# The Strassen part of the second MLP product: who makes the block sums and the low parts, in what pieces, and where the last combinations stand

## What was changed

The four weight sums S1 to S4 and the weight-side low parts of P5, P3 and P6 are computed by VectorE. GpSimd keeps the weight-side low parts of P1, P2, P7 and P4, each in four pieces of 512 columns instead of one instruction of 2048. The sums of both sides count on one semaphore, and VectorE takes at most one block sum or low part ahead of each of the four pairs of PSUM additions of a product (`work`), where before two or so stood together behind the second pair. ScalarE makes the hidden high part ahead of the weight high part for P1, P2, P3, P7 and P4. Of the last combinations, two per step are moved behind the first eight "last" tiles (`closing`), the others are moved to the stages of P6 and P7, and three small buffers of the final norm get other addresses.

```diff
@@ gpsimd @@
-            def a_low(q, n):
-                pool.wait_ge(s_dah, q + 1)
-                nc.gpsimd.tensor_tensor(ao_lo[q % 2][:, :, :], a_q[n][:, :, :], ao_hi[q % 2][:, :, :].bitcast(F),
-                                        ALU.subtract).then_inc(s_dal, 1)
-
-            def a_sum(dst, x, y, op):
-                nc.gpsimd.tensor_tensor(a_q[dst][:, :, :], a_q[x][:, :, :], a_q[y][:, :, :], op).then_inc(s_das, 1)
...
-                a_sum("a21", "a21", "a22", ALU.add)
-                a_low(q0 + 2, "a21")
...
+                for q, n in ((7 * sg, "a11"), (7 * sg + 1, "a12"), (7 * sg + 5, "a11"), (7 * sg + 6, "a22")):
+                    pool.wait_ge(s_dah, q + 1)
+                    for k in range(KH):
+                        nc.gpsimd.tensor_tensor(ao_lo[q % 2][:, k, :], a_q[n][:, k, :], ao_hi[q % 2][:, k, :].bitcast(F),
+                                                ALU.subtract).then_inc(s_plow if k == KH - 1 else s_wpart, 1)
@@ scalar @@
+                if name in ("P1", "P2", "P3", "P7", "P4"):
+                    values_high()
+                    weights_high()
                 else:
+                    weights_high()
+                    values_high()
@@ vector @@
+            def low(q, side):
...
+                nc.vector.tensor_tensor(dst[:, :, :], src[:, :, :], hi[:, :, :].bitcast(F), ALU.subtract).then_inc(s_dlow, 1)
+
+            def block_sum(sg, n):
...
+                for w in {"T1": (), "S1": (), "S2": (lowed(sg, "aP5"), summed(sg, "S1")),
+                          "S4": (summed(sg, "S2"), pool_lowed(sg, "P2")), "T2": (lowed(sg, "bP3"), summed(sg, "T1")),
+                          "S3": (summed(sg, "S2"), pool_lowed(sg, "P1")), "T3": (summed(sg, "T2"), lowed(sg, "bP1")),
+                          "T4": (summed(sg, "T2"), lowed(sg, "bP2"))}[n]:
+                    dve.wait_ge(*w)
+                part = a_q if n[0] == "S" else b_q
+                nc.vector.tensor_tensor(part[dst][:, :, :], part[x][:, :, :], part[y][:, :, :], op).then_inc(s_dsum, 1)
...
+            work = {"P1": ("T1", "bP2", "S1"), "P2": ("aP5", "bP5", "S2", "S4"), "P5": ("bP3", "T2", "aP3", "S3"),
+                    "P3": ("T3", "aP6", "bP6", "T4"), "P6": ("bP7",), "P7": ("bP4",), "P4": ("bP1",)}
...
                 for i in range(MP):
-                    if tail and name == "P4":
-                        combine_parts("P7", "P7", "P6", ALU.add, i)
-                        combine_parts("P4", "P4", "P7", ALU.add, i, combined[0])
-                        dve.wait_ge(s_cf, combined[0])
+                    job = jobs[i] if i < len(jobs) else None
+                    if job in D_SUMS:
+                        block_sum(sg, job)
+                    elif job and q + 1 < NQ:
+                        low(q + 1, job[0])
                     product_add(q, i)
+                    if tail and name == "P6":
+                        combine_parts("P2", "P2", "P1", ALU.add, i)
...
+            def closing(q):
+
+                i, n = q % MP, combined[0]
+                if q < MP:
+                    combine_parts("P7", "P7", "P6", ALU.add, i)
+                    combine_parts("P4", "P4", "P7", ALU.add, i, n + 1)
+                else:
+                    combine_parts("P3", "P3", "P6", ALU.add, i, n)
+                    combine_parts("P5", "P7", "P5", ALU.subtract, i, n)
...
                 nc.vector.tensor_tensor(v, ps[:, 0:w], v, ALU.add).then_inc(freeof(("last", q)), 1)
+                if q < 2 * MP:
+                    closing(q)
```

More of the change, by code:

```diff
@@ L75, in hymba_pool_dsa_step @@
     MP = KC // 2
-    NCF = 8 * MP
+    D_SUMS = {n: i + 1 for i, n in enumerate(("T1", "S1", "S2", "S4", "T2", "S3", "T3", "T4"))}
+    D_LOWS = {n: i + 1 for i, n in enumerate(("bP1", "bP2", "aP5", "bP5", "bP3", "aP3", "aP6", "bP6", "bP7", "bP4"))}
+    P_LOWS = {"P1": 1, "P2": 2, "P7": 3, "P4": 4}
     in_cols = ([QI0, QI0 + P, KI0] + [U0 + P * c for c in range(C4)] + [V0 + P * c for c in range(C4)]
@@ L238, in hymba_pool_dsa_step @@
         assert (NT - 1) * D * 4 <= 4 * AQ
-        ysrow = at("ysrow", A_V + 4 * HS, [NS, D], F)
+        ysrow = at("ysrow", A_V + 2 * HS + 4 * AQ, [NS, D], F)
         assert D * 4 <= 3 * HT * 4 and A_V + 4 * HS + 3 * HT * 4 <= A_W
@@ L250, in hymba_pool_dsa_step @@
         ygT = at("ygT", A_X + 2 * BQ, [P, KC, T], F)
-        ysqt = at("ysqt", A_W + 2 * WB, [P, 2, TG[0][1]], F)
-        ysq = at("ysq", A_W + 4 * WB, [P, NT * P], F)
+        ysqt = at("ysqt", A_V + 2 * HS + 4 * AQ + D * 4, [P, 2, TG[0][1]], F)
+        ysq = at("ysq", A_W + 9 * SB, [P, NT * P], F)
+        assert 2 * HS + 4 * AQ + D * 4 + 2 * TG[0][1] * 4 <= A_W - A_V and 9 * SB + NT * P * 4 <= 6 * WB
         act_high = (N_FF + 2, N_FF + 3, N_FF + FG + 1,)
@@ L521, in hymba_pool_dsa_step, with summed, lowed, pool_lowed @@
         Q_LOADED = 16 * NPG
-        s_das, s_dah, s_dal = sem("down_weight_sums"), sem("down_weight_high"), sem("down_weight_low")
-        s_dbs, s_dbh, s_dbl = sem("down_hidden_sums"), sem("down_hidden_high"), sem("down_hidden_low")
+        s_dsum = sem("down_block_sums")
+        s_dah, s_dbh = sem("down_weight_high"), sem("down_hidden_high")
+        s_plow, s_dlow = sem("down_low_by_gpsimd"), sem("down_low_by_vector")
+        def summed(sg, n):
+            return s_dsum, len(D_SUMS) * sg + D_SUMS[n]
+        def lowed(sg, n):
+            return s_dlow, len(D_LOWS) * sg + D_LOWS[n]
+        def pool_lowed(sg, n):
+            return s_plow, len(P_LOWS) * sg + P_LOWS[n]
         s_cf = sem("down_combined")
@@ L725, in _ @@
             for sg in range(1, SG):
-                q0 = 7 * (sg - 1)
                 stored_upto(FG + 2 * KH * (sg + 1))
-                sp.wait_ge(s_dbs, 4 * (sg - 1) + 2)
+                sp.wait_ge(*summed(sg - 1, "T2"))
                 b_load(sg, "b12")
-                sp.wait_ge(s_dal, q0 + 4)
+                sp.wait_ge(*lowed(sg - 1, "aP3"))
                 a_load(sg, "a12")
-                sp.wait_ge(s_dal, q0 + 5)
-                sp.wait_ge(s_das, 4 * (sg - 1) + 4)
+                sp.wait_ge(*lowed(sg - 1, "aP6"))
                 a_load(sg, "a21")
-                sp.wait_ge(s_dbl, q0 + 5)
-                sp.wait_ge(s_dbs, 4 * (sg - 1) + 4)
+                sp.wait_ge(*summed(sg - 1, "T4"))
+                sp.wait_ge(*lowed(sg - 1, "bP6"))
                 b_load(sg, "b22")
-                sp.wait_ge(s_dal, q0 + 6)
+                sp.wait_ge(*pool_lowed(sg - 1, "P7"))
                 a_load(sg, "a11")
-                sp.wait_ge(s_dbl, q0 + 6)
+                sp.wait_ge(*lowed(sg - 1, "bP7"))
                 b_load(sg, "b11")
-                sp.wait_ge(s_dbl, q0 + 7)
+                sp.wait_ge(*lowed(sg - 1, "bP4"))
                 b_load(sg, "b21")
-                sp.wait_ge(s_dal, q0 + 7)
+                sp.wait_ge(*pool_lowed(sg - 1, "P4"))
                 a_load(sg, "a22")
-            q0 = 7 * (SG - 1)
             stored_upto(DFF // P)
-            sp.wait_ge(s_dbs, 4 * (SG - 1) + 2)
+            sp.wait_ge(*summed(SG - 1, "T2"))
             hidden_in(hlast, DFF // P - FG, 0, s_hd[2])
-            sp.wait_ge(s_dal, q0 + 4)
+            sp.wait_ge(*lowed(SG - 1, "aP3"))
             for i in range(2):
                 sp.dma_start(wl_raw[i][:, :].rearrange("p (k n) -> p k n", k=FG), wf2[NG - 1, i]).then_inc(s_lw, 16)
-            sp.wait_ge(s_dal, q0 + 5)
-            sp.wait_ge(s_das, 4 * (SG - 1) + 4)
+            sp.wait_ge(*lowed(SG - 1, "aP6"))
             for i in range(2, FG):
                 sp.dma_start(wl_raw[i][:, :].rearrange("p (k n) -> p k n", k=FG), wf2[NG - 1, i]).then_inc(s_lw, 16)
-            sp.wait_ge(s_dbl, q0 + 5)
-            sp.wait_ge(s_dbs, 4 * (SG - 1) + 4)
+            sp.wait_ge(*summed(SG - 1, "T4"))
+            sp.wait_ge(*lowed(SG - 1, "bP6"))
             hidden_in(hlast, DFF // P - FG, 2, s_hd[3])
@@ L1049, in _ @@
                 ff_split(block_no(N_FF + FG + i), last, low)
-            def a_low(q, n):
-                pool.wait_ge(s_dah, q + 1)
-                nc.gpsimd.tensor_tensor(ao_lo[q % 2][:, :, :], a_q[n][:, :, :], ao_hi[q % 2][:, :, :].bitcast(F),
-                                        ALU.subtract).then_inc(s_dal, 1)
-            def a_sum(dst, x, y, op):
-                nc.gpsimd.tensor_tensor(a_q[dst][:, :, :], a_q[x][:, :, :], a_q[y][:, :, :], op).then_inc(s_das, 1)
-            for sg in range(SG):
[L1060 to L1064, removed]
-                a_sum("a21", "a21", "a22", ALU.add)
-                a_low(q0 + 2, "a21")
[L1067 to L1076, removed]
+            for sg in range(SG):
+                for q, n in ((7 * sg, "a11"), (7 * sg + 1, "a12"), (7 * sg + 5, "a11"), (7 * sg + 6, "a22")):
[3 more added lines that the diff above has]
+                                                ALU.subtract).then_inc(s_plow if k == KH - 1 else s_wpart, 1)
             for i in range(FG):
@@ L1080, in _ @@
                                         ALU.subtract).then_inc(s_wlo, 1)
```

(86 more changed lines are left out.)

## What the kernel has to compute

```python
D_MODEL = 1024; SEQ = 1024; DEC_BATCH = 8; DEC_SEQ = 4; D_FF = 4 * D_MODEL

def finish_layer(x, pool_out, attn_out, w_out, ln2, w_ff1, w_ff2):
    h = x + jnp.einsum('bte,ed->btd', jnp.concatenate([pool_out, attn_out], axis=-1), w_out)
    a = jnp.square(jax.nn.relu(jnp.einsum('btd,df->btf', rmsnorm(h, ln2), w_ff1)))
    return h + jnp.einsum('btf,fd->btd', a, w_ff2)

y_prompt = rmsnorm(yp, ln_f)
y_sample = rmsnorm(ys, ln_f)
```

## Baseline

| what | value |
|---|---|
| time, median of 3 (lowest, highest) | 1367.07 us (1362.38, 1369.3) |
| the profiled execution: time, span | 1365.83 us, 1363.9 us |
| TensorE matmul busy | 1287.0 us (94%) |
| VectorE busy | 832.2 us (61%) |
| GpSimd busy | 654.5 us (48%) |
| ScalarE busy | 593.2 us (43%) |
| mean granted TensorE clock | 0.98 |

### Its profile

One profiled execution on the slowest core, in us unless ns is written; L12 is line 12 of the kernel. 1 busy time (PEld: TensorE's weight loads), 2 busy tenths in 40 slices (PEclk: granted clock), 3 DMA queues, 4 the chain that ended last, 5 costly groups with the idle time before them and its releaser, 6 DMA issues.

```text
span 1363.9 us, 25942 instructions
## 1 busy us (share of the span) xinstructions
PE 1287.0 (94%) x10008; PEld 1190.0 (87%) x10008; DVE 832.2 (61%) x1678; ACT 593.2 (43%) x1099; POOL 654.5 (48%) x588
## 2 busy tenths in 40 slices
PE   5999999999998999999999999999979998986898
PEld 5859999995666899789999999999979998986798
DVE  6368997669874222148634334335578677598955
ACT  6445888638765223236443333334112323321334
POOL 5434984433312113121567667675448477385500
PEclk9999999999999999999999999999999998997899
DMA  6430124210011866871333233233801502402003
GB/s 191 94 85 16 48 55 126 82 29 1 2 32 56 301 207 202 287 236 36 115 117 112 90 115 116 89 111 143 297 1 42 210 1 94 158 1 94 32 1 127
DMA packets 140288, 141.72 MB, mean 104 GB/s; under 512 B 20888, under 2 KB 98840, under 8 KB 140159
## 3 DMA queue, kind: packets, MB, share of 16 engines
q1 hardware_dynamic: 121669, 116.31, 26.7%
q10 hardware_dynamic: 17842, 21.94, 4.5%
q0 software_dynamic: 656, 1.84, 0.6%
HBM read 111.87 MB, written 26.50 MB: 101 GB/s over the span
## 4 chain that ended last, share of the span: by engine, by line
PE 67%; DVE 13%; POOL 5%; issue 3%; ACT 2%; DMA 0%; SPq 0%; DVEq 0%; ACTq 0%; POOLq 0%
PE bank L2350 60%; POOL a L1057 3%; PE bank L2541 3%; DVE bo_lo L2177 3%; DVE b L2185 2%; PE bank L2640 2%; POOL ao_lo L1053 2%; DVE acc L2200 2%; DVE junk L1813 1%; DVE P_sum L2200 1%; PE bank L2595 1%; ACT sjunk L1226 1%; PE bank L2398 1%; ACT ao_hi L1536 1%; DVE acc L2216 1%
## 5 line engine op out<-in xcount | busy, mean ns | idle before, releaser
L2350 PE MATMUL bank<-bo_hi,ao_hi 128*128 128x264 f32 x672 | 196.8, 293 | 39.3 <-DVE bo_lo L2177 39.3
L2350 PE MATMUL bank<-bo_lo,ao_hi 128*128 128x264 f32 x672 | 195.1, 290 | 0.0
L2350 PE MATMUL bank<-bo_hi,ao_lo 128*128 128x264 f32 x672 | 195.0, 290 | 0.0
L777 POOL TENSOR_TENSOR w_hi<-w_raw,zero 128x256 fp32r<-128x256 f32 x108 | 68.2, 632 | 205.8 <-PE bank L2350 187.7
L2350 PEld LDWEIGHTS bank<-bo_hi,ao_hi 128*128 128x128 f32 x672 | 131.2, 195 | 40.8 <-DVE bo_lo L2177 40.8
L1053 POOL TENSOR_TENSOR ao_lo<-a,ao_hi 128x2048 fp32r<-128x2048 f32 x21 | 104.8, 4990 | 109.6 <-ACT ao_hi L1536 109.6
L2350 PE MATMUL bank<-xn_hi,w_hi 128*128 128x384 f32 (+1 forms) x456 | 150.6, 330 | 0.0
L2350 PE MATMUL bank<-xn_lo,w_hi 128*128 128x384 f32 (+1 forms) x456 | 147.3, 323 | 0.0
L2350 PE MATMUL bank<-xn_hi,w_lo 128*128 128x384 f32 (+1 forms) x456 | 146.9, 322 | 0.0
L2350 PEld LDWEIGHTS bank<-bo_lo,ao_hi 128*128 128x128 f32 x672 | 131.2, 195 | 0.0
L2350 PEld LDWEIGHTS bank<-bo_hi,ao_lo 128*128 128x128 f32 x672 | 131.1, 195 | 0.0
(11 more groups left out here) (322 smaller groups left out, 3565.4 us busy)
## 6 DMA issues: line engine op xcount, KB each, us to landing
page<-in_cache_k_dram SPq DMA_DIRECT2D x64, 256.0 KB, 3.6
page<-in_cache_v_dram SPq DMA_DIRECT2D x64, 256.0 KB, 3.4
hidden_dram<-stg ACTq DMA_DIRECT2D x56, 264.0 KB, 2.0
b<-hidden_dram SPq DMA_DIRECT2D x12, 1056.0 KB, 6.8
a<-in_w_ff_dram SPq DMA_DIRECT2D x12, 1024.0 KB, 8.6
w_raw<-in_w_ff_dram SPq DMA_DIRECT2D x22, 512.0 KB, 5.0
w_raw<-in_w_in_dram SPq DMA_DIRECT2D x18, 512.0 KB, 3.6
wr<-in_w_ff_dram SPq DMA_DIRECT2D x14, 512.0 KB, 4.6
```

What stands on the lines that cost most here:

```text
L777: nc.gpsimd.tensor_tensor(w_hi[n % 2][:, c], w_raw[n % 2][:, c], zero_w[:, 0:WP], ALU.add).then_inc(s_whi, 1)
L2350: return nc.tensor.matmul(out, lhsT, rhs, start=start, stop=stop)
```

## Measured

Change in run time: -2.6%.

With the change the kernel takes 1329.47 us (median of 4, 1327.2 to 1332.83), before it 1365.69 us (median of 4, 1362.38 to 1369.3): a ratio of 0.9736, 95% interval 0.970 to 0.9772, so 36.2 us faster. The time lies inside the predicted range, 7.5 us above the predicted value.

The account below looks back on a forecast made before the run. TensorE was taken as the bound: matmuls at full clock need 246 of 300 us, leaving 54 us of waits and lower clock; less 8 us that stay, 46 us gained. Predicted 1322 us, range 1313 to 1338.

Parts of the forecast that it names:

- Step 1: Strassen groups: TensorE waits 39.3 us in seven waits for VectorE's hidden low parts, late because of GpSimd's long sums and low parts.
- Step 2: VectorE and GpSimd hold a common access for a whole instruction: a VectorE sum takes 2.35 us alone, 6.59 beside GpSimd.
- Step 3: Groups, 1001 to 1301 us: matmuls need 246 of 300 us, 54 are waits and lower clock; VectorE nearly fills three products.
- Step 4: At P2, some 1 us per group stays, as GpSimd's weight low part shares the access with three VectorE jobs (3 us).
- Step 5: At the last tiles, 2 us stay ahead for the last low part, and 1 us because moved combinations make VectorE lag.
- VectorE's lag: At the last tiles, 1 us stays because the moved combinations, 16 of about 0.7 us, make VectorE late.
- The moved combinations: At the last tiles, 16 combinations of about 0.7 us make VectorE lag, a cost of 1 us.
- the tight products: The three products of seven that VectorE's four jobs and eight PSUM additions fill about to the end; 1 to 2 us stay.
- The rival on the other side: P2, P5 and P3: VectorE some 6 us late, nine times, clock falls, about 1375 us; slower by over 0.5% given 0.02.

## Afterwards

### Why the prediction came out right, and which of its terms did not

**The main cause.** The kernel became 36.2 us faster (1365.69 to 1329.47 us) because TensorE stands far less in the Strassen groups waiting for operand parts that VectorE and GpSimd made late: its idle time up to the last four blocks fell from 42.4 to 12.8 us, and matmul time from 256.7 to 247.0 us with the clock (granted 0.93 before, 0.99 after). Over half of the gain comes from one move, the four weight sums of each group from GpSimd to VectorE: with only these put back on GpSimd the ratio went from 0.9736 to 0.9882, 20 us back (19.1 us in the traces from the first Strassen matmul on). The rest has other causes. The longest wait of the first group, 8.93 us ahead of P2, stood behind four combinations that took 11.39 us beside GpSimd; it fell to 1.64 us with the sums on GpSimd and the rest of the change in place, and stayed at 8.92 us with only the last combinations moved. And moving the last combinations in the kernel before, with nothing else changed, gave a ratio of 0.9869, 13 to 18 us, much of it from waits of the last group that the other parts of the change also remove. The sums alone, the pieces alone and ScalarE's new order alone weren't run.

**Step 1: TensorE waits for hidden low parts, late because GpSimd's sums and VectorE's work hold each other up.** This held, but it was part of the mechanism. In the kernel before, middle group, ScalarE and then GpSimd:

```profile
1127.47 1.92 ACT L1536 ACTIVATE ao_hi<-a 128x2048 fp32r<-128x2048 f32 x1 [13.98 <-POOL a L1057]
1129.30 1.95 ACT L1541 ACTIVATE bo_hi<-b 128x2112 fp32r<-128x2112 f32 x1
```

```profile
1116.15 11.23 POOL L1057 TENSOR_TENSOR a<-a,a 128x2048 f32<-128x2048 f32 x2
1129.47 4.54 POOL L1053 TENSOR_TENSOR ao_lo<-a,ao_hi 128x2048 fp32r<-128x2048 f32 x1 [2.09 <-ACT ao_hi L1536]
```

ScalarE stood for 13.98 us in front of S4, and the hidden high part of P3, whose input was ready, stood in line behind that weight high part. Only then came VectorE's low part, at 1131.28 us, 4.96 us long beside GpSimd's. Of the 5.40 us that TensorE waited (to 1136.29 us) the hold explains 2.6 (4.96 against 2.35 us), and the late start behind the sum the rest. How much of the rest ScalarE's new order would have saved without moving the sums is open: GpSimd's weight low part ended at 1134.01 us, so at most 2.3 us of this wait (an estimate from these rows). The waits were named "for VectorE's hidden low part", and a wait's releaser is only the last link. With the sums on GpSimd in pieces of 512 columns VectorE was nearly free (2.98 us instead of 6.29 for the low part of P5), and the ratio was still 0.9848, as TensorE now waited 5.6 us in each group for the chain of sums.

**Step 2: the two engines hold a common access for a whole instruction.** This held. VectorE's 2112-column instruction takes 2.35 us alone, 6.29 beside sums of 4.6 us, and 2.6 to 3.1 beside pieces of 1.3 us. The Trainium skill, page "SBUF — State Buffer", section "SBUF: two separate sides", says that a GpSimd instruction that reads SBUF and a VectorE instruction with two SBUF inputs share a port pair as an exclusive lock: the one that starts first has it for the whole instruction, and the other is blocked. These rows agree with it. VectorE's additions out of PSUM, with one SBUF input, stay at 0.43 us beside GpSimd.

**Step 3: of 300 us in the groups 246 are matmuls at the upper clock and at most 54 can be gained, and VectorE, with four jobs in each of three products (P2, P5, P3), is filled about to their end.** This held. 2017 matmuls took 247.0 us, 246 was forecast. VectorE's four jobs and eight additions took 11.7 to 11.8 us in the middle group, against 11.7 us of matmuls, and fit in all three groups: there was no wait ahead of P5, P3 or P6. The 1 to 2 us that the prediction kept for these were 0.

**Step 4: some 1 us a group ahead of P2, for GpSimd's weight low part.** Right in two groups (1.07 and 1.06 us), wrong in the first (3.69), 5.8 us in all instead of 3. GpSimd in the changed kernel, the low part of P2 in the first and second group, and, between these two, P1's in the second, where VectorE does little but additions out of PSUM:

```profile
1009.37 11.37 POOL L1065 TENSOR_TENSOR ao_lo<-a,ao_hi 128x512 fp32r<-128x512 f32 x4 [15.48 <-ACT ao_hi L1528]
...
1084.77 5.42 POOL L1065 TENSOR_TENSOR ao_lo<-a,ao_hi 128x512 fp32r<-128x512 f32 x4 [6.26 <-ACT ao_hi L1528]
1096.43 8.72 POOL L1065 TENSOR_TENSOR ao_lo<-a,ao_hi 128x512 fp32r<-128x512 f32 x4 [6.24 <-ACT ao_hi L1528]
```

Four pieces take 5.42 us alone, 8.72 beside two VectorE jobs and 11.37 beside three. In the first group VectorE begins with four combinations at 1007.02 us, so that all its three jobs (1009.89 to 1019.60 us) fall on the pieces, which start at 1009.37. TensorE goes on at 1020.84, 0.1 us after the last piece. With the sums back on GpSimd VectorE had only two jobs there, the pieces took 9.31 us and the wait was 1.64 us: 2.05 of the 3.69 us are VectorE's third job, the first weight sum. That an earlier end of the combinations would remove the rest is argued from these rows, not run.

**Step 5: 2 us ahead of the last tiles, and 1 us for VectorE's lag behind them.** This step failed: the wait was 7.0 us, and what was lost behind it was 2.8 us, by the clock and not by VectorE's lag. Four combinations stand at the head of the last product in VectorE's order, where GpSimd makes the low parts of the last weights, and take 9.06 us instead of 2.56. With these four spread over the product before, the wait fell to 3.80 us and the kernel took 1323.8 to 1325.4 us, ratio 0.9676. And the moved combinations didn't cost TensorE anything by VectorE's lag: its idle time behind the start of the last tiles is 6.1 us before and after, and in the kernel before with only the combinations moved, where the wait ahead of these tiles was 1.69 us, TensorE did the same 112 matmuls in the first 19.7 us at a clock of 1.00 while VectorE was busy for 16.8 of them. What cost 2.8 us is the clock: after 7.0 us of waiting a 384-column matmul took 0.52 us instead of 0.34, and the granted clock of the next 19.7 us was 0.84, against 1.00 in the kernel before, where the wait had been 3.07 us. Part of the 2.8 us is the luck of this execution: the lower level lasted 6.2 us here, and behind the same 7.0 us wait it lasted 3.4 us with the sums put back, where the tail took 64.8 us and not 65.7.

**The moved combinations.** The prediction has them as a cost of 1 us and nowhere as a gain. They cost nothing and gained 13 to 18 us when moved alone. The forecast of the total came out in its range all the same, because it was the whole bound less what stays, whichever part of the change removes a wait; that its split among causes was incomplete doesn't show in the number.

**The sum.** Forecast: 54 - 8 = 46 us (a time of about 1321 us; 1322 was put down). Measured: 299.1 - 259.8 = 39.3 in the groups, less 2.8 behind them, 36.5 us. Of the 9.5 us between, 2.8 lie ahead of P2, 5.0 ahead of the last tiles and 1.8 in the clock behind them; what else was off (0.9 us in the length of the stretch, 0.8 us of matmul time over the bound, against the 1 to 2 us kept for the tight products and not used) cancels.

**The rival on the other side.** The prediction's way to end slower had VectorE, with four jobs in a row, some 6 us late in each of P2, P5 and P3. No such wait appeared; in the middle group the last low part for P3 ended at 1127.4 us, 1.2 us before TensorE took up P3. The spare time is small.

### What to carry to other kernels

Where two engines share an access, an instruction can cost its neighbour nearly its whole length (6.29 instead of 2.35 us here). Where a chain of work waits for an elementwise pass, put it on the engine that is twice as fast (2.3 against 4.6 us here) before cutting it into pieces: four pieces took 5.42 us where one instruction took 4.62, and more with the other engine's jobs in between, so they lengthen the chain. Follow a wait back past the engine that the row names: here through a queue in which a ready high part stood behind one that waited for a sum. Two parts of a change that cure the same wait don't add up (18 and 33 made 36 us), so undo each from the final kernel as well as doing it alone. And look in the undone kernel for waits that did not come back: of the first group's 8.93 us only 1.64 came back with the sums on GpSimd, so that wait didn't need the sums to move.

### What the runs showed of the hardware that was not expected

Cutting an instruction on GpSimd doesn't keep VectorE from holding it up: four pieces, with VectorE issuing jobs of 2.3 us with short gaps, took 11.37 us for what takes 5.42 alone, so the pieces waited 6.0 us, most of the 7.0 us that three such jobs take alone. The other way round, VectorE's combinations of 0.65 us took 2.3 us each (9.06 for four) beside GpSimd's instructions of 1024 columns.

For the clock, these are the waits of TensorE from the first Strassen product to the first last tile in the seven traces. Behind all waits of up to 2.79 us the matmuls stayed at the upper level; behind all of 3.12 us and more they ran at the lower one (0.42 us for 264 columns), at once or up to 1.4 us after the start. In between it went both ways: 2.84 us lost the upper level, 3.07 us kept it. The same wait of 3.7 us ahead of the first P2 was followed by the lower level from the first matmul on for 3.0 us (changed kernel with the old combinations) and from 1.4 us after the start for 3.5 us (changed kernel). Nor does a longer wait cost more: the lower level lasted 3.3 us behind 10.77 us, and 6.2, 3.4 and 4.0 us behind 7.0 us in three kernels.
